# Norms split straight from PSUM, and the modulation stream of the first block spread over later stages

## The diff under test

- Stream and modulation: `ada6` and `ada7` lie between the quarters of `in2` and `in4`; `ada4`, `ada5`, `ada9`, `ada10` and `ada11` between those of `out0`, `out1`, `up_attn`, `pq0` and `pq1`, all on VectorE. `ada8` is multiplied on TensorE (`ada_products`). GpSimd accumulates none.
- Key choice: the pooled up projection is multiplied around the transposes and index products of the key choice and copied to SBUF; ScalarE takes the index scores' relu.
- Norms: squares are summed by halves of a row as they come, the scaling is shared by ScalarE and VectorE, and high and low parts are made from PSUM in four pairs of chunks (`split_high`, `split_low`), for each of which the first product waits by itself. n1 and n2, which have a shift, still pass through SBUF.
- Second block: the 48 gates become extra columns of the last two recurrent blocks and are transposed; the position bias of the compression becomes a fifth group of columns; squares of queries and keys are taken earlier.
- Ends: the last two quarters of the expert values and of the down projection are multiplied bank by bank; the result is stored in four pieces.

The core of the diff:

```diff
+PAIRED = {"in2": "ada6", "in4": "ada7", "up_attn": "ada9", "out0": "ada4", "out1": "ada5", "pq0": "ada10",
+          "pq1": "ada11"}
...
-    for i in range(Z1B):
-        order += [f"in{i}"] + [f"ada{j}" for j in [i + 3] if 4 <= j < ADA_DVE]
-    order += [f"ada{j}" for j in range(ADA_DVE, ADA_B)]
-    order += ["up_attn", "up_pool", "out0", "out1", "pq0", "pq1"]
+    for name in [f"in{i}" for i in range(Z1B)] + ["up_pool", "ada8", "up_attn", "out0", "out1", "pq0", "pq1"]:
+        order += [name] + [PAIRED[n] for n in [name] if n in PAIRED]
...
+            def ada_products(j):
+
+                for q in range(QUARTERS):
+                    wait_loaded(pe, f"ada{j}", q)
+                    w = slot(f"ada{j}", q)
+                    for k in range(4):
+                        for c in range(2):
+                            last = pe.matmul(PS[:, 7, 4 * j + k:4 * j + k + 1], w[:, c, k * P:(k + 1) * P],
+                                             col("cT", 2 * q + c), start=(q == k == c == 0),
+                                             stop=(q == QUARTERS - 1 and c == 1), skip_group_check=True)
+                    free_slot(f"ada{j}", q, last)
...
+            def token_major(name, src, bank, per=2, rows=P, first=True, last=True, inner=NB, c0=0, norm=None,
+                            bank_done=None, quarters=range(QUARTERS)):
...
+                    if norm:
+                        pe.wait_ge(sem("norm_split"), nth_norm(norm, KC // 2, (per * h + per + 1) // 2))
...
+                if not bank_done:
+                    return
+                pair = (QUARTERS - 2, QUARTERS - 1)
+                for h in pair:
+                    wait_quarter(name, h)
+                outs = [(t, o) for t in range(T) for o in range(inner // NB)]
+                for t, o in outs:
+                    for h in pair:
+                        for i in range(per):
+                            c = c0 + per * h + i
+                            ins = product(pe, PS[:, bank(t, o), :], src[0:rows, c, t * P:(t + 1) * P],
+                                          slot(name, h, inner)[0:rows, i, o * NB:(o + 1) * NB], start=False,
+                                          stop=last and h == pair[1] and i == per - 1)
+                        if (t, o) == outs[-1]:
+                            free_slot(name, h, ins)
+                    if (t, o) != outs[-1]:
+                        ins.then_inc(sem(bank_done), 1)
...
+            def feature_major(name, q, width, place, norm=None):
 
                 wait_split(pe, quarter_no(name, q))
                 w = slot(name, q, P)
                 for c in range(KC):
+                    if norm:
+                        pe.wait_ge(sem("norm_split"), nth_norm(norm, KC // 2, c // 2 + 1))
                     ins = product(pe, place, w[:, c, 0:width], hT[:, c, :], start=(c == 0), stop=(c == KC - 1))
                 return ins
...
+            transposes("n1", XN1, "norm_scaled", nth_norm("n1", T, T))
             for i in range(Z1B):
-                if i == 0:
-                    pe.wait_ge(sem("n1_split"), 2)
                 if i >= 2:
                     pe.wait_ge(sem("z_kept"), 2 * (i - 1))
-                token_major(f"in{i}", hT, lambda t, o, i=i: (2 * i + t) % 4)
+                token_major(f"in{i}", hT, lambda t, o, i=i: 4 + (2 * i + t) % 4, norm="n1" if i == 0 else None)
...
+            def up_pool(*quarters):
+                token_major("up_pool", poolT, lambda t, o: 4 + 2 * t + o, per=1, inner=D, quarters=quarters)
+
+            pe.wait_ge(sem("pool_kept"), 4)
+            up_pool(0, 1)
             transposes("qk1", N1, "qk1_normed", 1)
-
+            up_pool(2)
             pe.wait_ge(sem("turned_kept"), kept_by("qk1", KC))
-            pe.wait_ge(sem("pool_kept"), 4)
             for t in range(T):
                 for h in range(HI):
                     lo = HD * (h % 2)
-                    last = pe.matmul(PS[:, 4 + 2 * t + h % 2, (h // 2) * S:(h // 2) * S + (t + 1) * P],
+                    last = pe.matmul(PS[:, 2 * t + h % 2, (h // 2) * S:(h // 2) * S + (t + 1) * P],
                                      NT1[lo:lo + HD, 5 + h // 2, t * P:(t + 1) * P],
                                      NT1[lo:lo + HD, 7, 0:(t + 1) * P], start=True, stop=True)
                 last.then_inc(sem("index_products"), 1)
-
+            up_pool(3)
+            pe.wait_ge(sem("y_pool_kept"), 4)
+            ada(6)
+            ada(7)
+            ada_products(8)
+            pe.wait_ge(sem("scored"), T)
             attention("a1")
 
             pe.wait_ge(sem("attn1_kept"), 2)
             token_major("up_attn", OT1, lambda t, o: 2 * t + o, per=1, inner=D)
-            token_major("up_pool", poolT, lambda t, o: 4 + 2 * t + o, per=1, inner=D)
-
-            pe.wait_ge(sem("m1_ready"), 1)
-            for j in range(4, ADA_B):
-                if j < ADA_DVE:
-                    wait_used(pe, f"ada{j}")
-                else:
-                    pe.wait_ge(sem("pool_step"), 11 * (j - ADA_DVE + 1))
-                ada(j)
+            wait_used(pe, "ada9")
+            ada(9)
...
-            pe.wait_ge(sem("gate1_kept"), 2)
             pe.wait_ge(sem("ada_kept"), 2)
-            for half in range(2):
-                token_major(f"out{half}", MT1, lambda t, o, half=half: 4 + 2 * t + half)
-
-            transposes("n2", XN1, "n2_scaled", T)
-            pe.wait_ge(sem("n2_split"), 2)
+
+            def out1(*quarters):
+                token_major("out1", MT1, lambda t, o: 5 + 2 * t, quarters=quarters)
+
+            token_major("out0", MT1, lambda t, o: 4 + 2 * t)
+            out1(0, 1, 2)
+            for j in (4, 5):
+                wait_used(pe, f"ada{j}")
+                ada(j)
+            out1(3)
+            transposes("n2", XN1, "norm_scaled", nth_norm("n2", T, T))
             for i in range(2):
                 for q in range(QUARTERS):
                     h = QUARTERS * i + q
-                    ins = feature_major(f"pq{i}", q, P, PS[:, h // 2, (h % 2) * S:(h % 2 + 1) * S])
+                    ins = feature_major(f"pq{i}", q, P, PS[:, 4 + h // 2, (h % 2) * S:(h % 2 + 1) * S],
+                                        norm="n2" if h == 0 else None)
                     free_slot(f"pq{i}", q, ins)
...
+            pe.wait_ge(sem("scores_kept"), 8)
+            for j in (10, 11):
+                wait_used(pe, f"ada{j}")
+                ada(j)
...
+            pair = (NK - 2, NK - 1)
+            for m in pair:
+                wait_split(pe, QUARTERS * AT["v0"] + m)
+            pe.wait_ge(sem("weights_split"), NK)
+            for t in range(T):
+                for half in range(2):
+                    for m in pair:
+                        b = QUARTERS * AT["v0"] + m
+                        last = product(pe, PS[:, 4 + 2 * t + half, :], staged[:, m % 4, t * P:(t + 1) * P],
+                                       parts(b)[:, half * NB:(half + 1) * NB], start=False, stop=False,
+                                       skip_group_check=True)
+                        if t and half:
+                            last.then_inc(multiplied[b % RING], 1)
+                    if not (t and half):
+                        last.then_inc(sem("v_done"), 1)
...
-                if k == 0:
+                width = RW if i < 2 * RB - 2 else GATE_ROWS.stop
+                free_slot(name, q, feature_major(name, q, width, PS[0:width, r_bank(i), 0:S],
+                                                 norm="n3" if i == 0 else None))
...
-                if k >= 0:
-                    w = slot(name, q, P)
-                    for t in range(T):
-                        for c in range(KC):
-                            ins = product(pe, PS[:, 7, t * HD + k * GATES // 2:t * HD + (k + 1) * GATES // 2],
-                                          hT[:, c, t * P:(t + 1) * P], w[:, c, RW:RW + GATES // 2],
-                                          start=(c == 0), stop=(c == KC - 1))
-                free_slot(name, q, ins)
...
+                    pe.wait_ge(sem("r_kept"), RB)
+                    for t in range(T):
+                        for k in range(2):
+                            last = pe.transpose(PS[:, 2, (2 * t + k) * 32:(2 * t + k) * 32 + GATES // 2],
+                                                GATE_IN[GATE_ROWS, k, t * P:(t + 1) * P],
+                                                ident[GATE_ROWS, GATE_ROWS])
+                    last.then_inc(sem("gates_turned"), 1)
+            pe.wait_ge(sem("gates_kept"), 3)
             transposes("q2", N2, "n2_filled", 1)
...
-                    pe.matmul(PS[:, kv, 0:KV * NCMP], w[:, l % (CLEN // 4), :],
-                              CT2[:, KV * kv:KV * (kv + 1), 2 * l:2 * l + CSTEP * (NCMP - 1) + 1:CSTEP],
-                              start=(l == 0), stop=(l == CLEN // 2 - 1))
-                for l in ls:
-                    last = pe.matmul(PS[:, 2 + kv, 0:1], w[:, l % (CLEN // 4), :],
```

(217 more changed lines are left out.)

175 lines of the change are left out of this document (81 added, 94 removed).

## What the kernel has to compute

```python
# first block; c is one vector, ada is cut into six parts of 1024
ada = c @ w_ada + b_ada            # shift1, scale1, gate1, shift2, scale2, gate2
h = rms_norm(x, g1) * (1 + scale1) + shift1
zq, zk, zv, ziq, zik, ziw, zp, zg = split(h @ w_in)
y_attn = dsa_attention(...) @ w_up_attn   # each query keeps the 64 best keys of an index score
y_pool = pool_mixer(zp, ...) @ w_up_pool
g_attn, g_pool = split(sigmoid(zg))
x = x + gate1 * ((g_attn * y_attn + g_pool * y_pool) @ w_out)
h2 = rms_norm(x, g2) * (1 + scale2) + shift2
x = x + gate2 * peer_ffn(h2, w_q, sub_keys, u, v)   # 16384 experts, 128 slots for a token
# second block
h = rms_norm(x, norm1_g)
# h @ w_in gives recurrent input and gate, queries, six sets of keys and values, 48 gates, two mixes
rec = (rg_lru(causal_dwconv(...)) * gelu(...)) @ w_rnn_out
att = nsa(...) @ w_attn_out               # compressed, selected and window attention
x = x + (sigmoid(m_r) * rec + sigmoid(m_a) * att) @ w_out
x = x + conv_gated_ffn(rms_norm(x, norm2_g))
```

## Where the time went without the edit

| | |
|---|---|
| median of 3 runs | 1860.54 us (1855.5 to 1861.64) |
| the profiled execution's own time | 1865.07 us |
| its span in the profile | 1863.3 us |
| PE busy | 1649.7 us (89%) |
| PEld busy | 1421.6 us (76%) |
| DVE busy | 1164.4 us (62%) |
| ACT busy | 834.7 us (45%) |
| POOL busy | 1150.3 us (62%) |
| mean granted TensorE clock | 0.944 |
| read from HBM | 284.70 MB |
| chain that ended last | PE 77%, DVE 11%, POOL 3%, ACT 3%, DMA 3%, issue 2% |

### Profiler output for the unedited kernel

One profiled execution on the slowest core, in us unless ns is written; L12 is line 12 of the kernel. 1 busy time (PEld: TensorE's weight loads), 2 busy tenths in 40 slices (PEclk: granted clock), 3 DMA queues, 4 the chain that ended last, 5 costly groups with the idle time before them and its releaser, 6 DMA issues.

```text
span 1863.3 us, 27808 instructions
## 1 busy us (share of the span) xinstructions
PE 1649.7 (89%) x10051; PEld 1421.6 (76%) x10051; DVE 1164.4 (62%) x1676; ACT 834.7 (45%) x1413; POOL 1150.3 (62%) x482
## 2 busy tenths in 40 slices
PE   2676587799999999999999997799979989869998
PEld 2555334799999999978888886799868855469986
DVE  6677612299957777778888886645434274158760
ACT  1334201455557666645554443366544443044442
POOL 0657401489996666678888885656854700058886
PEclk9999678899999999999999999798988999989999
DMA  7575123255454434345555554344432501335553
GB/s 259 213 249 196 58 89 124 91 181 175 171 183 145 140 137 147 137 154 193 193 191 191 192 192 141 125 162 155 161 133 102 181 23 46 124 125 182 186 185 126
DMA packets 78967, 286.95 MB, mean 154 GB/s; under 512 B 8737, under 2 KB 9249, under 8 KB 78754
## 3 DMA queue, kind: packets, MB, share of 16 engines
q1 hardware_dynamic: 78160, 283.51, 43.8%
q10 hardware_dynamic: 722, 2.27, 0.3%
HBM read 284.70 MB, written 1.05 MB: 153 GB/s over the span
## 4 chain that ended last, share of the span: by engine, by line
PE 77%; DVE 11%; POOL 3%; ACT 3%; DMA 3%; issue 2%; ACTq 0%; SPq 0%; DVEq 0%; POOLq 0%
PE PS L341 21%; PE PS L342 20%; PE PS L343 20%; PE PS L339 6%; POOL low L1730 3%; DMA ring<-in_stream 2%; DVE region L1299 2%; PE PS L663 2%; PE PS L662 1%; PE PS L443 1%; DVE hTl L1206 1%; DVE hTh L1205 1%; PE PS L710 1%; ACT region L892 1%; PE PS L506 1%
## 5 line engine op out<-in xcount | busy, mean ns | idle before, releaser
L1730 POOL TENSOR_TENSOR low<-ring,high 128x1024 fp32r<-128x1024 f32 x448 | 1108.5, 2484 | 695.9 <-ACT high L844 695.4
L844 ACT ACTIVATE high<-ring 128x1024 fp32r<-128x1024 f32 x448 | 471.8, 1058 | 509.1 <-PE PS L343 414.9
L341 PE MATMUL PS<-hTh,high 128*128 128x256 f32 (+1 forms) x1728 | 495.9, 287 | 32.8 <-DVE hTl L1206 28.2
L342 PE MATMUL PS<-hTl,high 128*128 128x256 f32 (+1 forms) x1728 | 491.9, 285 | 0.0
L343 PE MATMUL PS<-hTh,low 128*128 128x256 f32 (+1 forms) x1728 | 491.4, 284 | 0.0
L341 PE MATMUL PS<-high,hTh 128*128 128x512 f32 (+1 forms) x928 | 365.7, 394 | 34.2 <-POOL low L1730 19.2
L342 PE MATMUL PS<-low,hTh 128*128 128x512 f32 (+1 forms) x928 | 362.1, 390 | 0.0
L343 PE MATMUL PS<-high,hTl 128*128 128x512 f32 (+1 forms) x928 | 361.8, 390 | 0.0
L341 PEld LDWEIGHTS PS<-hTh,high 128*128 128x128 f32 (+1 forms) x1728 | 324.4, 188 | 34.9 <-DVE hTl L1206 29.3
L1514 DVE TENSOR_TENSOR hTl<-region,hTh 128x256 fp32r<-128x256 f32 x128 | 289.2, 2260 | 56.5 <-ACT hTh L1027 56.5
L342 PEld LDWEIGHTS PS<-hTl,high 128*128 128x128 f32 (+1 forms) x1728 | 324.4, 188 | 0.1
(11 more groups left out here) (275 smaller groups left out, 1719.9 us busy)
## 6 DMA issues: line engine op xcount, KB each, us to landing
ring<-in_stream SPq DMA_DIRECT2D x536, 512.0 KB, 3.2
X<-in_x SPq DMA_DIRECT2D x1, 1024.0 KB, 5.0
region<-in_band ACTq DMA_DIRECT2D x1, 1024.0 KB
result<-X SPq DMA_DIRECT2D x1, 1024.0 KB, 4.0
region<-in_skeys ACTq DMA_DIRECT2D x1, 512.0 KB
region<-in_consts ACTq DMA_DIRECT2D x1, 352.0 KB, 2.9
region<-in_wpool ACTq DMA_DIRECT2D x1, 256.0 KB
cols<-in_cols SPq DMA_DIRECT2D x1, 228.0 KB, 5.1
```

Of the source, the lines that this page charges most:

```text
L341: pe.matmul(out_, sh, mh, start=start, stop=False, **kw)
L342: pe.matmul(out_, sh, ml, start=False, stop=False, **kw)
L844: act.activation(high[:, b % RING, :], ring[:, b % RING, :], ACT.Copy).then_inc(rounded[b % RING], 1)
L1730: pool.tensor_tensor(low[:, b % RING, :], ring[:, b % RING, :], high[:, b % RING, :].bitcast(F32), ALU.subtract).then_inc(left[b % RING], 1)
```

## A guess before measuring

TensorE was taken to bound the kernel, busy in 1649.7 of 1863.3 us. Gains less 8 us given back summed to 94 us, cut to 88 for waits that only move: 1772 us, between 1745 and 1806.

## On the chip

New time over old: 0.9486, so faster.

The changed kernel took 1763.0 us (median of 3 runs, 1759.85 to 1768.22) against 1860.54 us: 97.5 us less, a ratio of 0.9486 with a 95% interval of 0.9441 to 0.9531.

The account below looks back on a forecast made before the run.

Parts of the forecast that it names:

- Norms, 36 us predicted: All four norms: pairs split straight from PSUM and sums of squares begun per half leave about 30 of 66 us waiting.
- waits that only move: Whole kernel: the summed gain of 94 us was cut to 88 us for waits that shift instead of vanishing.
- Input projection, 19 us: Input projection: with two modulation blocks left, five blocks run at TensorE's pace, two at the stream's: about 88 us, 19 less.
- 8 us given back: Up, output and query projections: modulation quarters now share the stream there, so some 8 us come back.
- Pooled projection and sums, 10 and 5 us predicted: Key choice: half the pooled up projection's 27.75 us fits there, 10 less; 24 small modulation multiplications also, 5 us.
- The delay of the key choice, predicted at 4 us: Key choice: the pooled up projection may delay its transposes by some 4 us.
- Squares, 9 us predicted: Second block: taking the squares earlier removes perhaps 9 us of a 13.0 us TensorE wait.
- gates and squares (10 and 9 predicted): Second block: 96 gate multiplications shrink to four transposes, about 10 us less; earlier squares save perhaps 9 us.
- Bias, 11 us: Second block: four runs of 16 one-column multiplications, up to 3.32 us each, fold into others, 11 us less.
- Store, 2 us: End of the kernel: storing the result in four pieces gives 2 us.

## Review

### Why the prediction was right, and which of its steps were not

The kernel was predicted at 1772 us and took 1763.0. Direction and size were right, but several terms were wrong in opposite directions, so that the sum came this close is in part luck.

**The main cause.** The gain is a sum, and its largest single part is the norms: with the old norms alone put back the kernel took 1791.4 us, 28.4 of the 97.5 us. Before, TensorE waited 39.0 us for the split and 27.3 us for scaled rows; in the changed kernel 1.2 and 14.3 us. Gates and position bias put back gave 1777.6 us (14.6 us), and the pooled projection with the sums of blocks 6 to 8, taken out of the key choice and put behind the attention's projection, with the gating in its old form, cost 9.6 us (1776.9 against 1767.3 us). With modulation blocks 4 to 9 put back between the quarters of the input projection the kernel took 1767.3 us: 4.3 us for their place in the stream, which the intervals do not tell from nothing. These four make 56.9 us; the rest was read from the traces and not undone by itself.

**Norms, 36 us predicted: 28.4 measured.** The mechanism held at n3 and n4, the norms of the second block, where the trace with the old norms returned 12.3 and 11.9 us. At n1 and n2, those of the first, it returned 2.5 to 7.4 us in all, as three traces with the new first block differ by 4.9 us at its end: as soon as the rows were split earlier, TensorE waited for GpSimd's low parts of the first weights (25.8 us in the changed kernel, 13.7 with the old norms; 8.7 us in one piece ahead of the input projection). The prediction cut its sum by 6 us for waits that only move; this was one of them, and it belonged to the first block.

**Input projection, 19 us, with 8 us given back: the failed step of the sum.** The stage did fall from 108.4 to 85.1 us, near the predicted 88. The prediction's own figures do not give that 88: five blocks at a seventh of 86.1 us and two at 16.5 us make 94.5 us. In the trace the two blocks that share the stream took 13.7 and 13.9 us, the first block 13.7 us and the other four 10.8 to 11.1 us. But with modulation blocks 4 to 9 back between its quarters, and the stage at 106.9 us, the whole kernel took 4.3 us more, and from the first product to the first expert block it was 0.7 us longer than in the changed kernel's trace, and 4.5 and 5.1 us longer than in two kernels that differ from it in the second block only: of some 22 us, 17 to 21 were given back. The prediction priced the return at 8 us, from 16 quarters at 2.06 us against 28 us of TensorE's work, which make 5 us. Compared with that kernel, the change paid 8.9 to 10.4 us in the key choice, 4.7 to 8.0 us in the output projection and 2.3 to 2.8 us in the expert queries. The key choice's part was not in the sum at all: ada8's 64 one-column passes took 13.65 us on TensorE and the attention stood behind them; with a quarter of them the kernel took 1754.0 us, 9.0 us less. They ran at a granted clock of 0.50, to which it had fallen while TensorE stood still ahead of the sums (168.1 to 172.5 us). In the kernel before, 16 such passes took 1.71 us at a clock of 1.00 and 3.32 us at 0.50, so at the higher one the 64 would have taken some 7 us (an estimate from these rows), and most of the overrun would be gone.

**Pooled projection and sums, 10 and 5 us predicted.** Put back behind the attention's projection, with the old gating, they cost 15 us in their stages and 9.6 us in the whole kernel. The delay of the key choice, predicted at 4 us, was 8: two quarters of the pooled projection run ahead of the transposes that VectorE waits for (7.1 us).

**Squares, 9 us predicted: nothing.** With the squares late again the kernel took 1759.6 us, and the wait ahead of the queries' transposes was 11.9 us instead of 10.6. Before, VectorE waited 41.3 us for these squares; they were the last to come:

```profile
1376.45 3.35 DVE L1572 TENSOR_REDUCE region<-region 128x48 f32<-128x3072 f32 x1 [41.27 <-ACT region L1114]
```

But what came next to last also moved: without the gates' small products the stream does not pause, GpSimd is busy almost all through, and VectorE's recurrence takes 76.5 us (1227.5 to 1304.0 us) instead of 53 us. With gates and bias put back and the squares early, that wait is 2.9 us, and the stretch from the end of the recurrent projection to the queries' transposes takes 70.7 us, against 80.7 us before. So gates and squares (10 and 9 predicted) look like one gain: from the recurrent projection's start to the queries' transposes the time fell by 17.5 us, and putting back either alone returned 2.8 or 0.5 us of it in the traces. Both were not put back together.

**Bias, 11 us: 12.6.** The compression fell from 22.6 to 10.0 us and took 24.4 us with the bias put back. **Store, 2 us: 3.8**, read from the traces, together with the last products made bank by bank.

**What was not in the sum.** Read from the traces only: with the pooled projection and sums put back, the stretch from the input projection to the attention's up projection takes 53.3 us against 61.1 before. GpSimd is idle where it had accumulated blocks 10 and 11 (busy 38.45 of 41 us before), and VectorE scales queries and keys in 7.6 us instead of 10.9; its scoring takes 3.5 us instead of 7.5, as ScalarE takes the relu and the sum needs fewer operations. The stretch from the up projection to the next transposes takes 43.6 against 55.0 us, since the sums of blocks 4, 5, 10 and 11 (8.1 and 3.4 us) left it. These 19 us, of which the prediction had 5 for sums, made up for much of what failed above. They were not tried alone. The mean granted clock of TensorE rose from 0.944 to 0.965; how much of the gain goes with that was not separated.

VectorE's slower operations agree with the Trainium skill, "SBUF — State Buffer", section "SBUF: two separate sides": a VectorE operation with two SBUF inputs and a GpSimd operation that reads SBUF exclude each other, since they share a pair of ports. Here a multiplication of 84 by 1024 took 1.22 us with GpSimd idle and 3.31 us beside it, a scan of 84 by 256 some 0.61 us (four in 2.43) and 2.76 us (four in 11.04).

### What to carry to other kernels

A stage that a stream paces gets shorter when its loads are moved, but here most of that time was paid where the bytes landed: add up both ends before counting a gain. Two waits that end close together can be one gain: ask what comes next to last, and whether the change slows it. Filling TensorE's idle time behind a wait is free only if the filler ends before the wait does; here 13.65 us of filler, at half the full clock, overran by 7.6 us.

### What the runs showed of the hardware

A float32 product with one moving column took as long here as the load of its weights: for the 64 passes with ada8's blocks of 128 by 128 as weights, PE was busy for 13.79 us and PEld for 13.77 us, 0.21 us a pass. The granted clock was 0.50 all through them, its lower level (1.2 GHz); the 0.80 of the window from 141 to 190 us is a mean over both levels. Between 1262 and 1273 us of the changed kernel GpSimd was busy for all of the 11.00 us and VectorE's four scans filled them; in the kernel before, at 1299.3 us, four scans took 2.43 us with GpSimd idle. Taking work from TensorE slowed VectorE here.
